# A hybrid decoder step: the projection block with a two-lane threshold search and page loads on two queues, and the last value units on the keys' queue

## The edit

The constants stage also loads the first three tiles of x. The normalisation stage loads the first weight tile, and GpSimd instead of VectorE subtracts the low halves. In the projection block the prompt scores start at step 7 instead of 10 and go through the first pair of indexer heads in all tiles before the second; SyncE and GpSimd each load half of the indexer key pages, and a round of samples takes five steps instead of four. The prompt's search goes in two lanes of three tiles: one lane is counted before the other lane's bit is chosen. Twelve passes instead of eight stand ahead of the samples' own scores. The taps use a ring of six buffers and three pieces per channel tile. In sample attention the last four value units go by the keys' queue into the keys' ring.

```diff
 # constants
+            for t in range(3):
+                sp.dma_start(k.view(k.xc_at + t * D, D), a["x_prompt"][0, t * P:(t + 1) * P, :]).then_inc(k.x_loaded[t], 16)
 # normalisation
+        @block.gpsimd
+        def _(pool):
+            for t in range(n):
+                r = rows_of(t)
+                for half in range(2):
+                    part, cols = slice(4 * half, 4 * half + 4), slice(t * P, t * P + r)
+                    pool.wait_ge(rounded, 2 * t + half + 1)
+                    pool.tensor_tensor(k.f_lo[:, part, cols], tmp[t % 2][half][:, :, 0:r], k.f_hi[:, part, cols], ALU.subtract).then_inc(rest, 1)
+            raw = k.view(k.low_at, KD, P)
+            sp.dma_start(raw[:, :, 0:DI + NI], w[:, :, OFF_KI:OFF_KI + DI + NI]).then_inc(k.ix_landed[0], 16)
+            sp.dma_start(raw[:, :, DI + NI:DI + NI + 2 * G], w[:, :, OFF_A:OFF_A + 2 * G]).then_inc(k.ix_landed[0], 16)
-                if t:
-                    low(t - 1)
-            low(n - 1)
 # Threshold: step() is parted in two
+    def tally_lane(self, dve, tiles, n):
+        rows = self.scores[tiles[0]][0]
         if n:
             dve.wait_ge(self.chosen, self.ready[tiles[0]])
         for i in tiles:
             self.tally(dve, i, self.value[0:rows, i:i + 1] if n else 0.0, ALU.is_ge, self.count)
-        dve.wait_ge(self.counted, self.n_counted)
+        self.tallied[tiles[0]] = self.n_counted
+    def choose_lane(self, dve, tiles, n):
+        part = slice(tiles[0], tiles[-1] + 1)
+        rows = self.scores[tiles[0]][0]
+        dve.wait_ge(self.counted, self.tallied[tiles[0]])
...
 # projection block
+    order = (7, 4, 2, 6, 5, 3)
+    top = Threshold(k, [(P, k.scP[t]) for t in order] + [(NS, scS)], m.at)
+    LANES = (PROMPT[0:3], PROMPT[3:6])
-             for t in range(FIRST_SEL, NT) for c in range(0, (t + 1) * P, 512) for f in range(2)]
-    P_AT = 10
+             for f in range(2) for t in range(FIRST_SEL, NT) for c in range(0, (t + 1) * P, 512)]
+    P_AT = 7
-    OWN_AT = S_AT + 16
-    LAST = 3 * NF - 2
-    due = lambda s, first: max(0, min(Threshold.PASSES, (s + 1 - first) * Threshold.PASSES // (LAST - first)))
+    S_STEP = 5
+    OWN_AT = S_AT + 4 * S_STEP
+    LAST, EARLY = 3 * NF - 1, 12
+    def due_p(s):
+        if s < OWN_AT + 2:
+            return max(0, (s + 1 - PREP_AT) * EARLY // (OWN_AT + 2 - PREP_AT))
+        return EARLY + min(Threshold.PASSES - EARLY, (s - OWN_AT - 1) * (Threshold.PASSES - EARLY) // (LAST - OWN_AT - 2))
...
 # SyncE
-                if n in (3, 4):
-                    for x in range(2 * (n - 3), 2 * (n - 3) + 2):
-                        load_pages(x)
+                if n == 3:
+                    for x in range(2):
+                        load_pages(sp, x)
                 for s in range(3 * n, 3 * n + 3):
-                    y, u = divmod(s - S_AT, 4)
-                    if 0 <= y < 3 and u < 2:
-                        for bb in (2 * u, 2 * u + 1):
-                            load_pages(4 * (y + 1) + bb)
+                    y, u = divmod(s - S_AT, S_STEP)
+                    if 0 <= y < 3 and u == 0:
+                        for bb in range(2):
+                            load_pages(sp, 4 * (y + 1) + bb)
 # GpSimd
+                if n == 3:
+                    for x in range(2, 4):
+                        load_pages(pool, x)
...
+                for s in range(3 * n, 3 * n + 3):
+                    y, u = divmod(s - S_AT, S_STEP)
+                    if 0 <= y < 3 and u == 1:
+                        for bb in range(2, 4):
+                            load_pages(pool, 4 * (y + 1) + bb)
 # VectorE
-                while done_p < due(s, PREP_AT):
-                    top.step(dve, PROMPT, done_p)
+                while done_p < due_p(s):
+                    for i, lane in enumerate(LANES):
+                        top.tally_lane(dve, lane, done_p)
+                        if i or done_p:
+                            top.choose_lane(dve, LANES[1 - i], done_p - (1 - i))
                     done_p += 1
 # sample attention
+            for n in range(k.stream.first_late, len(loads)):
+                sp.wait_ge(k_turned, 4 * (n + 1))
+                k.stream.load_late_values(sp, n)
-            for n in range(KV_RING, len(loads)):
+            for n in range(KV_RING, k.stream.first_late):
                 pool.wait_ge(v_used, (n - KV_RING) // 2 + 1)
                 k.stream.load_values(pool, n)
```

More of the change, by code:

```diff
@@ L250, in stage_constants @@
     landed = k.sem("const_landed")
-    stage = k.view(k.xc_at, NC_COLS)
+    stage = k.view(k.xc_at + 3 * D, NC_COLS)
+    k.x_loaded = k.sems("norm_loaded", 3)
     small = 6 + CW + G
@@ L291, in stage_norm @@
     stat = k.view(m.take(3 * (NT + 1)), 3, NT + 1)
-    loaded = k.sems("norm_loaded", 3)
+    loaded = k.x_loaded
     names = ("squared", "rooted", "rstd", "normed", "turned", "kept", "rounded", "rest")
@@ L296, in stage_norm @@
     with nc.Block() as block:
+        @block.gpsimd
[6 more added lines that the diff above has]
+                    pool.tensor_tensor(k.f_lo[:, part, cols], tmp[t % 2][half][:, :, 0:r], k.f_hi[:, part, cols], ALU.subtract).then_inc(rest, 1)
         @block.sync
         def _(sp):
-            for t in range(n):
-                if t >= 3:
-                    sp.wait_ge(normed, t - 2)
+            w = k.a["w_in"][0].rearrange("(k p) n -> p k n", p=P)
+            raw = k.view(k.low_at, KD, P)
+            sp.dma_start(raw[:, :, 0:DI + NI], w[:, :, OFF_KI:OFF_KI + DI + NI]).then_inc(k.ix_landed[0], 16)
+            sp.dma_start(raw[:, :, DI + NI:DI + NI + 2 * G], w[:, :, OFF_A:OFF_A + 2 * G]).then_inc(k.ix_landed[0], 16)
+            for t in range(3, n):
+                sp.wait_ge(normed, t - 2)
                 sp.dma_start(tiles[t][0:rows_of(t), :], load(t)).then_inc(loaded[t % 3], 16)
@@ L346, in keep @@
                     dve.tensor_tensor(tmp[t % 2][half][:, :, 0:r], src, g, ALU.mult).then_inc(kept, 1)
[L348 to L353, removed]
             norm(0)
@@ L395, in __init__ @@
         self.n_counted, self.n_chosen, self.junk_used = 0, 0, [0, 0]
-        self.ready = {}
+        self.ready, self.tallied = {}, {}
     def place(self, i):
@@ L415, in tally @@
             self.junk_used[h] = self.n_counted
-    def step(self, dve, tiles, n):
-        part = slice(tiles[0], tiles[-1] + 1)
+    def tally_lane(self, dve, tiles, n):
         rows = self.scores[tiles[0]][0]
@@ L528, in stage_mixer_projection @@
     qi_dup = k.view(m.take(NI * 2 * DI), NI, 2 * DI)
-    tap = [k.view(tap_at + j * 512, 512) for j in range(CW)]
-    assert tap_at + CW * 512 <= LASTING
+    NTAP = 6
+    c_pieces = [(0, 384), (384, 384), (768, 256)]
+    tap = [k.view(tap_at + j * 384, 384) for j in range(NTAP)]
+    assert tap_at + NTAP * 384 <= LASTING
     xc = k.view(k.xc_at, CF, SEQ + CW - 1)
@@ L551, in stage_mixer_projection @@
     smp = [k.view(m.take(NS), NS) for _ in range(2)]
-    top = Threshold(k, [(P, k.scP[t]) for t in range(FIRST_SEL, NT)] + [(NS, scS)], m.at)
+    order = (7, 4, 2, 6, 5, 3)
+    top = Threshold(k, [(P, k.scP[t]) for t in order] + [(NS, scS)], m.at)
     assert top.end <= k.split
     PROMPT, SAMPLE = list(range(NT - FIRST_SEL)), [NT - FIRST_SEL]
+    LANES = (PROMPT[0:3], PROMPT[3:6])
     names = ("w_hi", "w_lo", "made", "kept", "turned", "turn_kept", "dup", "halved",
@@ L587, in stage_mixer_projection, with due_s, load_pages @@
     S_AT = PREP_AT + 1
-    OWN_AT = S_AT + 16
-    LAST = 3 * NF - 2
-    due = lambda s, first: max(0, min(Threshold.PASSES, (s + 1 - first) * Threshold.PASSES // (LAST - first)))
-    NH = NI * DS
+    S_STEP = 5
[5 more added lines that the diff above has]
+        return EARLY + min(Threshold.PASSES - EARLY, (s - OWN_AT - 1) * (Threshold.PASSES - EARLY) // (LAST - OWN_AT - 2))
+    def due_s(s):
+        return max(0, min(Threshold.PASSES, (s - OWN_AT - 1) * Threshold.PASSES // (LAST - OWN_AT - 2)))
+    NH = NI * DS
+    def load_pages(q, x):
+        half, g, bb = x // 8, x // 4 % 2, x % 4
+        if x >= 4:
+            q.wait_ge(s_turned, x - 3)
+        for p in range(NPG // 2):
+            at = (4 * g + bb) * NPG + half * (NPG // 2) + p
+            page = q.value_load(k.table[0:1, at:at + 1], min_val=0, max_val=a["cache_kidx"].shape[1] - 1)
+            q.dma_start(pages[x % 4][:, p, :], a["cache_kidx"][0, bass.ds(page, 1), :, :].rearrange("a p d -> p (a d)")).then_inc(landed[x % 4], 16)
     with nc.Block() as block:
@@ L600, in load @@
                 kind, f, off, cols = tiles[n]
[L601 to L618, removed]
+                sp.wait_ge(w_lo, n)
+                sp.dma_start(raw, w[:, :, off:off + P]).then_inc(raw_landed, 16)
             load(1)
@@ L648, in send_turned, with add_taps @@
                 pool.dma_start(rows.rearrange("(t p) n -> p t n", p=P)[:, :, f * P:(f + 1) * P], stage_t[n % 2]).then_inc(out_t[n % 2], 16)
-            def add_taps(i):
+            def add_taps(f, c):
+                i = 3 * f + c
```

(65 more changed lines are left out.)

## The program it belongs to

```python
h = rmsnorm(x, norm_mix)
proj = h @ w_in                      # q, k, v, indexer q/k/w, conv channels, a, b, z
logits = einsum('bqhd,bsd->bqhs', qi, ki_all) * IDX_DIM ** -0.5
score = einsum('bqhs,bqh->bqs', relu(logits), wi)
_, sel = lax.top_k(where(causal, score, -inf), n_sel)   # n_sel = 256
o_a = softmax attention over the selected keys          # 8 heads x 64
conv = silu(width-4 causal depthwise conv of the q/k/v channels)
o_b = gated_delta_rule(...)                             # 4 heads, chunks of 64
x = x + concat(o_a, o_b) @ w_out
x = x + square(relu(rmsnorm(x) @ w_up)) @ w_down
```

## Baseline

| | |
|---|---|
| median of 3 runs | 2375.82 us (2372.8 to 2376.07) |
| profiled execution, its time | 2374.31 us |
| profiled execution, its span | 2372.7 us |
| mean granted TensorE clock | 0.922 |
| TensorE busy | 2023.0 us (85%) |
| VectorE busy | 1278.8 us (54%) |
| ScalarE busy | 632.2 us (27%) |
| GpSimd busy | 295.7 us (12%) |

### One profiled run, no edit

How to read it: one execution, slowest core, us unless ns; L and a number is a source line. 1 busy time by engine, 2 the same in 40 slices (tenths; PEclk the granted TensorE clock), 3 DMA queues, 4 the chain that set the end, 5 groups by cost and what they waited for, 6 DMA issues and landing times. The chain is left out here.

```text
span 2372.7 us, 31180 instructions
## 1 busy us (share of the span) xinstructions
PE 2023.0 (85%) x11672; PEld 1676.5 (71%) x11672; DVE 1278.8 (54%) x2225; ACT 632.2 (27%) x1248; POOL 295.7 (12%) x296
## 2 busy tenths in 40 slices
PE   2797789986179988758989986979999999999998
PEld 1786689985037877635664433869988899889986
DVE  3144379999745564667643323654444444544456
ACT  3242122555141111015532212432121122111112
POOL 0111112666120010000012231000000000000000
PEclk8898889998569998969999987989999999999999
DMA  4222322110100000133059856411111111111112
GB/s 114 55 81 76 91 66 73 53 36 10 46 0 1 1 1 3 33 119 135 2 183 322 296 165 216 129 57 42 45 63 36 36 45 61 38 36 37 44 54 76
DMA packets 150276, 176.42 MB, mean 74 GB/s; under 512 B 37241, under 2 KB 107898, under 8 KB 149997
## 3 DMA queue, kind: packets, MB, share of 16 engines
q1 hardware_dynamic: 136844, 129.85, 17.7%
q0 software_dynamic: 13280, 44.57, 5.8%
HBM read 155.86 MB, written 18.01 MB: 73 GB/s over the span
## 5 line engine op out<-in xcount | busy, mean ns | idle before, releaser
L2184 PE MATMUL banks<-front_h_hi,front_w_hi 128*128 128x364 f32 (+1 forms) x744 | 255.7, 344 | 27.5 <-POOL front_w_lo L660 27.5
L2184 PE MATMUL banks<-h_hi,ml_up_hi 128*128 128x364 f32 (+1 forms) x768 | 253.0, 329 | 8.9 <-DVE ml_up_lo L2520 8.9
L2185 PE MATMUL banks<-h_lo,ml_up_hi 128*128 128x364 f32 (+1 forms) x768 | 252.9, 329 | 0.0
L2186 PE MATMUL banks<-h_hi,ml_up_lo 128*128 128x364 f32 (+1 forms) x768 | 252.8, 329 | 0.0
L2185 PE MATMUL banks<-front_h_lo,front_w_hi 128*128 128x364 f32 (+1 forms) x744 | 249.2, 335 | 0.0
L2186 PE MATMUL banks<-front_h_hi,front_w_lo 128*128 128x364 f32 (+1 forms) x744 | 248.9, 334 | 0.0
L412 DVE TENSOR_SCALAR_CACHE_REDUCE work<-arena,work 128x384 bf16<-128x384 f32 (+6 forms) x224 | 245.7, 1148 | 0.5
L2559 DVE TENSOR_TENSOR x<-x,banks 128x512 f32<-128x512 f32 x256 | 175.8, 687 | 125.5 <-PE banks L2186 125.3
L2184 PE MATMUL banks<-ml_down_hi,ml_hid_hi 128*128 128x512 f32 (+1 forms) x576 | 224.5, 390 | 2.5 <-DVE ml_hid_lo L2539 2.5
L2185 PE MATMUL banks<-ml_down_lo,ml_hid_hi 128*128 128x512 f32 (+1 forms) x576 | 224.4, 390 | 0.0
L2186 PE MATMUL banks<-ml_down_hi,ml_hid_lo 128*128 128x512 f32 (+1 forms) x576 | 224.1, 389 | 0.0
(11 more groups left out here) (384 smaller groups left out, 3417.8 us busy)
## 6 DMA issues: line engine op xcount, KB each, us to landing
upper<-in_cache_v POOLq DMA_DIRECT2D x128, 256.0 KB, 3.8
upper<-in_cache_k SPq DMA_DIRECT2D x128, 256.0 KB, 4.4
arena<-in_w_up SPq DMA_DIRECT2D x32, 512.0 KB, 4.3
arena<-in_w_down SPq DMA_DIRECT2D x32, 512.0 KB, 5.8
work<-in_w_in SPq DMA_DIRECT2D x30, 512.0 KB, 3.9
op_raw<-in_w_out SPq DMA_DIRECT2D x24, 512.0 KB, 3.6
work<-in_x_prompt SPq DMA_DIRECT2D x8, 512.0 KB, 3.7
work<-in_cache_kidx SPq DMA_DIRECT2D x128, 32.0 KB, 1.8
```

The lines of the kernel that those rows point to most:

```text
L2184: pe.matmul(out, lh, rh, start=start, stop=False)
L2185: pe.matmul(out, lh, rl, start=False, stop=False)
L2186: return pe.matmul(out, ll, rh, start=False, stop=stop)
```

## Expected

The prediction took VectorE to end the projection block, through own scores, remaining search passes and finishing. Savings of 34 + 35 + 6 = 75 us gave 2301 us; no range was given, but the strongest opposite case was about 2396 us.

## Timing with the edit

Faster: a run takes 1.8% less time than it did.

The changed kernel takes 2332.53 us (median of 4 runs, 2327.18 to 2334.66) against 2374.68 us for the kernel before (median of 4): 42.1 us less, a ratio of 0.982 (95% interval 0.9801 to 0.9838). The forecast was 2301 us.

What follows compares the result with a forecast made beforehand.

Steps and rivals of the forecast that it cites:

- VectorE sets the end of the block: Projection block: own-score time, remaining search passes and finishing on VectorE set its end; TensorE's 51.7 us wait there shrinks.
- The samples' own scores come 34 us earlier: Normalisation and projection block: page queues, low halves on GpSimd and an earlier first weight tile bring these scores 34 us forward.
- The pages' part: Projection block: two queues and five steps return about 25 of TensorE's 38.3 us page loss; the extra step costs about 5.
- The start: Normalisation: nine low-half subtractions moved to GpSimd give about 9 us, the earlier first weight tile about 5 us.
- the 9 us for the low halves: Normalisation: nine tiles' low halves, each 1.28 us of VectorE, go to GpSimd, saving about 9 us.
- The earlier loads: Start of the kernel: earlier x loads were given nothing, since the small parameters queue behind them.
- Four passes fewer behind the own scores, and half a microsecond hidden by the two lanes in each of the rest: 35 us: Threshold search: 12 passes ahead instead of 8 save 25 us; two lanes hide 10 us over the 20 left.
- The last value units by the keys' queue return 6 us: Sample attention: the last four of 32 units by the keys' queue return perhaps 6 of TensorE's 17.4 us value wait.
- GpSimd's 64 page issues may stand in the way of the weights' low halves, at 1.48 us each: 95 us: Strongest way to the other side: page issues delay low halves, adding 95 us of TensorE time, about 2396 us; no chance given.

## Looking back

### Why the direction was right and the size was not

The kernel is 42 us faster where 75 us were forecast. Most of what is missing lies in the threshold search behind the samples' own scores: the forecast gave it 35 us, and it won 0.2 us, because the two lanes gave back what the passes moved ahead had taken away. A bit is fixed by two short VectorE instructions, the choosing steps; a subtraction or addition that GpSimd is running holds them until it ends, and two lanes have twice as many of them. Three things won: indexer pages on two queues, which bring the samples' own scores forward; search passes put ahead of those scores, into time in which VectorE waited for TensorE; and the last value units on the keys' queue. Each was undone alone: with all pages on SyncE's queue the kernel took 34.2 us more, with 7 instead of 11 passes ahead of the own scores 28.3 us more, with all values on GpSimd's queue 15.2 us more. One part of the change lost: with the search back in one lane the kernel took 2319.1 us, 13.4 us less. These figures don't add up to 42, since they share one path, and since neither the kernel with all pages in one queue nor the one with 7 passes ahead has the old schedule.

- **VectorE sets the end of the block.** Right. The finishing on VectorE ends the block in both kernels, TensorE waits 51.7 us for it before and 58.3 us after. That the wait would shrink was wrong: the search won nothing behind the own scores, while TensorE's own end moved forward by 29.7 us.
- **The samples' own scores come 34 us earlier.** They came 19.7 us earlier. The pages' part was sized well, as far as is known: 25 us less 5 us for the extra step was forecast, and 17.5 us were won from the first projection product to the own scores; that stretch holds other parts of the change too. The start was not: of 14 us, 2.3 us came. The wait for the first weight's low half shrank by 4.1 us, near the 5 us forecast; the 9 us for the low halves were not there. The forecast took VectorE's subtraction of the low halves, 1.28 us a tile, for time on the path. VectorE waits for ScalarE's squares and roots in each tile; without the subtraction it waited 2.06 us, with it 0.86 us, and a tile took 4.38 and 4.29 us. With the subtraction back on VectorE the kernel took 2331.69 us, the same within a microsecond. The earlier loads were partly paid back, it seems: the constants stage waits 23.5 instead of 20.2 us for its last small load, with three tiles of x ahead of it in the queue. That part was not undone alone.
- **Four passes fewer behind the own scores, and half a microsecond hidden by the two lanes in each of the rest: 35 us.** This is the step that failed. It was three passes (11 ahead, not 12, against 8), and what they took away, the two lanes gave back: the search ended 257.2 us behind the own scores before and 257.1 us after. The forecast read one choosing step of 0.87 us as a wait for the last count. It was a step held by GpSimd: it ended at 569.77 us, a tap addition of GpSimd at 569.79. A choosing step takes 0.16 us; 30 steps of the kernel before and 51 of the changed one took over 0.35 us, and all 30, and 50 of the 51, start while GpSimd runs a subtraction or an addition, and end when that instruction does. The last one starts 0.3 us ahead of a subtraction and ends with it too. A pass that meets none took 5.63 us in one lane, so there was almost nothing to hide, and takes 5.88 us in two, with four choosing steps for two. Behind the own scores the held steps cost 39.5 us over their normal length, 28.5 us before. With GpSimd's tap additions cut to one column the same VectorE program spent 53.2 us in choosing steps instead of 77.1 us, and the kernel took 20.2 us less. So the three passes, about 17 us, were paid back by 11 us of holds and 21 times 0.25 us of extra steps. The kernel with the search back in one lane confirms it: it needed 240.2 us from the own scores to the end of the search, 17 us less than the kernel before.
- The Trainium skill, in "SBUF — State Buffer", section "SBUF: two separate sides", says that VectorE and GpSimd share one pair of ports, which is locked for a whole instruction, and that a VectorE operation of certain kinds (a fast mode that uses both ports, or two inputs in SBUF) waits for a running GpSimd operation. By that rule held steps end with GpSimd's instruction, and the traces agree: 444.07 against 444.04 us, 445.04 against 445.10 us. That it is the ports, no run here shows, and which kinds of VectorE instructions are held was not tried one by one.
- **The last value units by the keys' queue return 6 us.** The mechanism was right and the term too small: TensorE's wait for values fell from 17.4 to 4.7 us, and the forecast gave a third of it. With all values on GpSimd's queue again the kernel took 15.2 us more by the medians and 10.9 us more by the two traces, 10.3 us of it in that wait. Behind the block the change won 16.7 us by the traces; what won the other 6 us is not shown.
- **GpSimd's 64 page issues may stand in the way of the weights' low halves, at 1.48 us each: 95 us.** They did, at a tenth of that price. The 1.48 us took in a single wait of 52.6 us; an issue here takes 1.15 us in the trace. Only two of TensorE's waits for low halves, 6.7 and 3.0 us, end right behind a run of issues, and with all pages on SyncE's queue both are gone. Over the whole span these waits went only from 27.5 to 30.1 us, since the first of them and the later ones shrank. What the forecast did not see was the other side of it: in one queue the pages stand in the way of the weight tiles, for which ScalarE waited 50.6 us with all pages there, 30.4 us before, 6.3 us after.

### What to carry to other kernels

Before a dependent step is hidden behind other work, look at its shortest occurrence beside its longest, and at what the neighbouring engine runs at the end of a long one: a step of 0.16 us that sometimes takes 2 us is held by something, and splitting it makes more of it to be held. Taking work off an engine pays only if that engine does not wait again right after: read the idle time in front of its next instruction first. Loads that are wanted at the same time by different consumers are worth trying on different queues: what one stream costs may show as a wait of the other stream's consumer, here 50.6 us of ScalarE's. Issues moved to another engine stand in front of that engine's own work, and what they delay has to be priced too, here 9.7 us of TensorE's waits for GpSimd's subtractions.

### What the runs showed of the hardware

GpSimd's elementwise instructions held short VectorE instructions until they ended, so the longer GpSimd's instruction, the longer the hold: choosing steps of three columns took from 0.16 us to 2.68 us, the longest one the whole of a weight's subtraction (2.35 us) and the 0.3 us ahead of it. GpSimd's issues of loads did not hold them: the five steps of the changed kernel that started with over 0.35 us of such an issue left took their normal length. The long counting instructions on VectorE showed no hold: a count of 128x1024 scores took 1271 ns on average in the changed kernel and 1273 ns in the kernel before, 1282 ns at most. Of the sample's choosing steps only the second kind, with two tensors read, was ever held: in the changed kernel the first took 146 ns on average over the 32 passes, the second 592 ns.
